# The transposed inverse of a recurrent mixer's block solve: by transposition and a ScalarE copy in place of a third product and a sum

### Which function is being tuned?

```python
def wkv7_scan(r, w, k, v, kk, a, s0, reverse):
    def step(s, inp):
        r_t, w_t, k_t, v_t, kk_t, a_t = inp
        s_kk = jnp.einsum('bhvk,bhk->bhv', s, kk_t)
        s = (s * w_t[:, :, None, :] - s_kk[..., None] * (kk_t * a_t)[:, :, None, :]
             + v_t[..., :, None] * k_t[..., None, :])
        return s, jnp.einsum('bhvk,bhk->bhv', s, r_t)
...
    s_fin, ys = lax.scan(step, s0, xs, reverse=reverse)
```

### What was edited?

In levels 1 to 5 the third product and its sum fall away. PE instead transposes the inverse of level j - 1 at level j (from 2 on), behind `cx`, into PSUM bank 3, and ScalarE copies it to `invT` behind its copy of `cx`. The product `xcx` of level j waits for that copy. At level 6, `xy` and its sum stay, and use the `invT` that was copied there.

```diff
@@ PE
                         mm = eng.matmul(bank(d, 1)[:, s], m.ct[d][j % 2][:, s], m.inv[d][:, s], start=True, stop=True)
                     mm.then_inc(pe[d].sem, pe[d].one(f"cx{j}", n))
+                    if j > 1:
+                        for h in range(4):
+                            s = slice(h * P, (h + 1) * P)
+                            mm = eng.transpose(bank(d, 3)[:, s], m.inv[d][:, s], ident)
+                        mm.then_inc(pe[d].sem, pe[d].one(f"inv_turned{j - 1}", n))
 
                 def level_xy(j, d, n):
-                    eng.wait_ge(*act[d](f"cx{j}", n))
-                    eng.wait_ge(*vec[d](f"xy{j - 1}", n))
+                    eng.wait_ge(*act[d](f"inv_turned{j - 1}" if j > 1 else "cx1", n))
                     if j < 6:
                         for h in range(4):
                             s = slice(h * P, (h + 1) * P)
                             mm = eng.matmul(bank(d, 2)[:, s], m.invT[d][:, s], m.cx[d][:, s], start=True, stop=True)
                         mm.then_inc(pe[d].sem, pe[d].one(f"xcx{j}", n))
+                        return
                     for h in range(4):
                         s = slice(h * P, (h + 1) * P)
                         mm = eng.matmul(bank(d, 3)[:, s], m.cx[d][:, s], m.invT[d][:, s], start=True, stop=True)
@@ ScalarE
                 def level_cx(j, d, n):
                     eng.wait_ge(*pe[d](f"cx{j}", n))
                     eng.activation(m.cx[d][:, :], bank(d, 1), ACT.Copy).then_inc(act[d].sem, act[d].one(f"cx{j}", n))
+                    if j > 1:
+                        eng.wait_ge(*pe[d](f"inv_turned{j - 1}", n))
+                        eng.activation(m.invT[d][:, :], bank(d, 3), ACT.Copy).then_inc(act[d].sem, act[d].one(f"inv_turned{j - 1}", n))
```

More of the change, by code:

```diff
@@ L446, in stage_rwkv @@
     PE_POINTS = (["ranks_turned", "logits", "cumulated", "rows_turned", "products", "c0"]
-                 + [f"{x}{j}" for j in range(1, 7) for x in (("cx", "xcx", "xy") if j < 6 else ("cx", "xy"))] + ["rhs", "u", "end"])
+                 + ["cx1", "xcx1"] + [p for j in range(2, 7) for p in (f"cx{j}", f"inv_turned{j - 1}", f"xcx{j}" if j < 6 else "xy6")]
+                 + ["rhs", "u", "end"])
     V_POINTS = (["logits_biased", "gates", "exclusive", "factors", "keys_turned", "masked", "c0t", "xy0"]
-                + ["state_scaled"] + [f"{x}{j}" for j in range(1, 7) for x in (("inv", "xy") if j < 6 else ("xy",))] + ["y_kept", "state_kept"])
+                + ["state_scaled"] + [f"inv{j}" for j in range(1, 6)] + ["xy6", "y_kept", "state_kept"])
     A_POINTS = (["rank_tanh", "rank_copied", "tanh", "decays_read", "decays", "queries_turned"]
-                + [f"cx{j}" for j in range(1, 7)] + ["rhs", "u"])
+                + ["cx1"] + [p for j in range(2, 7) for p in (f"cx{j}", f"inv_turned{j - 1}")] + ["rhs", "u"])
     G_POINTS = ["norm"] + [f"level{j}" for j in range(1, 7)]
```

### Where does the old version spend its time?

The page is one execution under the profiler, slowest core; times in us unless marked ns, Lnnn a source line. Parts: engine busy times, 40 slices in busy tenths (PEclk is TensorE's granted clock), DMA queues, the critical chain, the costliest instruction groups (busy, mean ns, idle before and its releaser), DMA issues. The chain is left out here.

```text
span 5804.1 us, 39401 instructions
## 1 busy us (share of the span) xinstructions
PE 3294.3 (57%) x12134; PEld 1754.5 (30%) x12134; DVE 3766.1 (65%) x7387; ACT 642.9 (11%) x1592; POOL 2768.9 (48%) x2848
## 2 busy tenths in 40 slices
PE   7978789946226053270579886788350713506226
PEld 2467626522012021020134775545110201202002
DVE  1056555498787887878530666628968878788674
ACT  0012212101000010010110122311000100001001
POOL 0022230366666666666630223115666666666665
PEclk9999899979668587695799897799685966858669
DMA  6100150599999999999961000029999999999999
GB/s 249 48 5 1 33 173 30 181 383 353 374 357 377 372 350 377 355 368 373 354 240 36 3 1 17 15 90 346 357 371 374 363 374 357 374 375 346 374 352 345
DMA packets 438180, 1483.20 MB, mean 256 GB/s; under 512 B 47514, under 2 KB 54802, under 8 KB 436306
## 3 DMA queue, kind: packets, MB, share of 16 engines
q0 software_dynamic: 368640, 1342.34, 61.0%
q1 hardware_dynamic: 69332, 138.35, 6.9%
HBM read 1466.17 MB, written 11.73 MB: 255 GB/s over the span
## 5 line engine op out<-in xcount | busy, mean ns | idle before, releaser
L1741 PE MATMUL ps<-z,o 128*128 128x512 f32 x2560 | 1292.9, 639 | 825.9 <-ACT o L1654 414.1
L1773 DVE CUSTOM_DVE_ANT_0 z<-z,ps 128x1024 f32<-128x1024 f32 x1280 | 1507.2, 1216 | 204.6 <-issue 190.4
L1596 POOL DMA_INDIRECT z<-in_peer_u,experts x1280 | 1211.5, 947 | 717.6 <-DVE state L1773 381.3
L1596 POOL DMA_INDIRECT z<-in_peer_v,experts x1280 | 1220.8, 954 | 663.2 <-issue 332.4
L1798 DVE SCALAR_TENSOR_TENSOR ps<-z,state,ps 128x1024 f32<-128x1024 f32 x630 | 809.3, 1285 | 395.5 <-DMA z<-in_peer_v,experts 322.7
L1741 PEld LDWEIGHTS ps<-z,o 128*128 128x128 f32 x2560 | 469.5, 200 | 1644.4 <-issue 1178.5
L1669 PE MATMUL ps<-const,hT 128*128 128x128 f32 x80 | 17.8, 395 | 1344.8 <-issue 1061.8
L1669 PEld LDWEIGHTS ps<-const,hT 128*128 128x128 f32 x80 | 14.4, 206 | 1350.2 <-issue 1154.2
L431 PE MATMUL ps<-w,hT 128*128 128x512 f32 (+1 forms) x960 | 365.6, 543 | 1.8 <-DVE hT L401 1.8
L1654 ACT ACTIVATE o<-const,state 128x128 f32<-128x128 f32 x640 | 230.5, 396 | 1145.8 <-PE ps L1741 567.9
L679 POOL TENSOR_TENSOR kn<-kn,neg_half 128x4 f32<-128x4 f32 x20 | 20.1, 1007 | 484.1 <-DVE kn L717 400.7
(11 more groups left out here) (363 smaller groups left out, 4649.8 us busy)
## 6 DMA issues: line engine op xcount, KB each, us to landing
w<-in_w_mod SPq DMA_DIRECT2D x12, 2048.0 KB, 8.0
gate<-in_w_mod SPq DMA_DIRECT2D x96, 256.0 KB, 3.0
w<-in_w_in SPq DMA_DIRECT2D x10, 2048.0 KB, 8.1
z<-in_peer_u,experts POOLq DMA_INDIRECT x1280
z<-in_peer_v,experts POOLq DMA_INDIRECT x1280
w<-in_peer_wq SPq DMA_DIRECT2D x8, 2048.0 KB, 9.2
w<-in_w_out SPq DMA_DIRECT2D x4, 2048.0 KB, 9.0
scores<-rows SPq DMA_DIRECT2D x8, 1024.0 KB
```

What stands on the lines that cost most here:

```text
L1596: eng.indirect_dma_start(m.ring[j % RING], None, at_layer_rows(table), bass.IndirectOffsetOnAxis(ap=m.experts[:, t % 2, k:k + 1], axis=0)) ...
L1741: mm = eng.matmul(m.ps[:, 4 + n, :], m.diag[:, (done + q) % DIAGS, :], row_j[:, n * 512:(n + 1) * 512], start=(q == 0), stop=(q == SLOTS / ...
L1773: eng.tensor_tensor_reduce(row_j, row_j, h_rows, 1.0, 0.0, ALU.mult, ALU.add, m.acts[:, k:k + 1]).then_inc(used_v, 1)
```

### How fast was the old version?

| | |
|---|---|
| time, median of 3 runs | 5806.03 us (5798.27 to 5806.11) |
| the profiled execution's own time | 5805.91 us |
| its span in the trace | 5804.1 us |
| PE (matrix products) busy | 3294.3 us, 57% |
| DVE (VectorE) busy | 3766.1 us, 65% |
| ACT (ScalarE) busy | 642.9 us, 11% |
| POOL (GpSimd) busy | 2768.9 us, 48% |
| granted TensorE clock, whole span | 0.808 of full speed |

### What happened to the run time?

The edit hardly moved the run time (+0.5%).

The changed kernel takes 5831.09 us (median of 9 runs, 5814.83 to 5848.32), against 5803.18 us (10 runs) for the kernel before on the same chip: ratio 1.005, 95% interval 1.0037 to 1.0062. It is 28 us slower. On another chip, where the kernel before takes 5771.95 us, the changed one takes 5794.62 us: ratio 1.0041, interval 1.0026 to 1.0056, 23 us.

The account below looks back on a forecast made before the run. The prediction took the mixer's serial loop of doubling levels, with no engine full, as the bound. Eighteen turns at +1.1 us (20 us) and two last turns (6 us) gave +26, less a little for overlap: 5829 us, range 5810 to 5846.

Parts of the forecast that it names:

- its terms for the longer path: Scan of both layers: 20 us from eighteen turns, 6 us from two without preparation, together +26 less a little.
- The time goes into the serial loop: Mixer's doubling levels: a serial loop with no engine full; the second ScalarE copy lies on it, 0.6 us more.
- The rival: All 20 turns: PE's and VectorE's time set the turn, 50 us less, 5756 us; chance 0.10 for faster by over 0.2%.
- The terms of a turn: Turn with preparation: level 2 +0.5, level 3 +0.4, level 4 absorbs 0.9, level 5 +0.6, level 6 +0.5; +1.1 us.
- ScalarE's second copy: On the loop ahead of the products of levels 2 to 6: 0.6 us more where nothing hides it.
- the removed sum: VectorE, 0.69 us: gates no longer behind a sum in level 3; level 4's row starts earlier and absorbs 0.9 us.
- the group of four transpositions: On PE, five groups added, about 0.5 us each; in level 6, 0.5 us ahead of the preparation's products.
- the copies: Two turns with no preparation beside them: 5 x 0.6 us each, 6 us together.

### Why the prediction hit the time, and which of its steps missed

The forecast was 5829 us, 23 us above the 5806 us of the kernel before that it started from; its terms add up to 26 us, less a little. A difference of 28 us was measured, from 5803.18 to 5831.09. The number is better than its reckoning: its terms for the longer path were 7 us too large in sum, and a second cause, worth about 7 us, was missing. That the two made up for each other is luck.

Some terms first. The mixer's scan has ten turns in each of two layers. Each builds one tile's inverse in six levels. In nine of them another tile is prepared beside it on the same engines; the last turn has no preparation. A turn is measured from one copy of the output on VectorE (`y_kept`) to the next, and is called undisturbed where it has the length of the kernel's shortest turns of its kind, to 0.02 us; TensorE's granted clock is full there. The half-clock loss is what the scan takes above the sum of its undisturbed turns (16 with a preparation and 2 last ones, in both layers).

- **The time goes into the serial loop, although PE and VectorE have less to do: right.** The loop runs from one product to VectorE's sum, to the next product, to ScalarE's copy and back. With the third product and its sum left out and nothing put in their place, an undisturbed turn fell only from 34.70 to 33.59 us, although PE's busy time in it fell by 4.3 us. In a last turn it stayed at 28.92.
- **The rival, that PE's and VectorE's busy time set the turn and the kernel gets 50 us faster: wrong**, by the same run. (The 28.05 of 32.50 us that it read are a window shorter than a turn; a whole one is 29.98 of 34.70 us, the same 86%.)
- **The terms of a turn: right in sign, and too large in sum.** Forecast +0.5 us in level 2, +0.4 in level 3, 0.9 taken back in level 4, +0.6 in level 5 and +0.5 in level 6, together +1.1 us. Measured +0.44, +0.23, -0.84, +0.49 and +0.43, together +0.75 us. The term that was most mis-sized is ScalarE's second copy: reckoned at its shown 0.60 us, while two copies in a row start 0.49 us apart (at 607.41 and 607.90 us of the changed kernel's trace), so it adds 0.49. That is 0.11 us too much in each of levels 3 and 5. In level 3 the removed sum also gave back 0.26 us, where the forecast took 0.2 off its 0.6; and the group of four transpositions adds 0.44 us in levels 2 and 6, and not 0.5. In a last turn the copies cost 5 x 0.49 = 2.44 us and not 3.0. In all the path explains 18 x 0.75 + 2 x 2.44 = 18.4 us, not 26.
- **Which part of the change costs it.** With the transpositions but without ScalarE's copies, an undisturbed turn is 35.19 us; with the copies and a single group of transpositions, at level 1, it is 34.57; with both 35.45; with neither 33.59. The transpositions alone cost 1.60 us a turn, the copies alone 0.98, both 1.86, since in levels 3 and 5 they run beside each other. PE's instruction order is the larger cost: four transpositions of 0.11 us each stand ahead of the preparation's products in levels 2 and 6, and nothing hides them. The removed product and sum give back 1.11 us (0.26 in level 3 and 0.84 in level 4, where a row of VectorE operations behind that sum sets the pace), which leaves +0.75. With the sums kept and only the products left out it was 0.50. Only in a last turn are the copies all of the cost. The forecast put the whole cost of levels 3 and 5 on the copy; there the transpositions alone would cost 0.36 us, and the copy 0.49.
- **What the forecast left out: TensorE's clock.** In some turns the granted clock is half for a short stretch (1.2 and not 2.4 GHz), mostly at level 5, behind PE's wait for VectorE in level 4. The half-clock loss was 10.2 and 8.8 us in two traces before, 16.8 and 16.1 us in two after: about 7 us of the change's cost. It grew in the turns with a preparation, from 5.8 and 7.2 us to 13.8 and 13.6. With the removed products computed again and thrown away, PE was busy 90% of an undisturbed turn and not 79%, an undisturbed turn stayed at 35.45 us, the loss in the turns with a preparation fell to 0.4 us, and the kernel from 5794.62 to 5783.94 us. That PE has less to do in the loop is thus shown to be what brings the clock down more often in these turns. The length of the wait in level 4 alone is not it: 1.92 us before, 1.48 after, 0.59 with the idle products. The Trainium skill, page "TensorE: Matmul & The Clock Gate", section "HAM oscillation — how this bites in real kernels", tells of a kernel in which waits for DMA inside a loop bring the lower clock back in every pass. This trace agrees in part: the waits here are for VectorE, and the lower clock comes back in some turns only, 8 of 16 after the change on that chip and 5 before.

So the main cause of the slower kernel is the longer path, 18.4 us, of transpositions ahead of the preparation's work on PE and of a second copy in the loop; about 7 us more are PE time at half the clock. These add up to 25 us; the rest up to the measured 28 us (23 us on the other chip) is within the scatter of the runs, 13 us wide before and 34 us wide after.

In the turns with a preparation the kernels lose the more to the clock the less PE has to do: 0.4 us at 90% busy, 5.8 and 7.2 at 86%, 13.8 and 13.6 at 79%, and 20.1 to 30.9 us in four incomplete kernels at 76 to 79%. The share alone doesn't settle it, as 79% stands for 13.8 and for 20.1. Nor does it explain the last turns: with the idle products they lost 6.2 us together, without them 3.0 and 2.5, and with copies and one group of transpositions 26.4. Where the idle time lies may matter too; no run here settles that. The incomplete kernels also compute on other values, which can't be ruled out as a part.

### What carries over to other kernels?

In a serial loop over several engines, price a change by the start-to-start distances on the loop and by what each engine's own order puts ahead of the next step; work taken from an engine that waits anyway gives back only the places where another step stood behind it, here 1.11 us of a turn for 7.9 us of work left out (five products of 0.89 and five sums of 0.69). Ask too what the work that goes away did for TensorE's clock: the changed kernel with idle products in PE's waits was 11 us faster, and the kernel before without the third product and its sum, whose path was 1.11 us a turn shorter, was 14 us slower. Where a turn repeats many times, compare the undisturbed turns of two traces first and then count the disturbed ones; the total alone would have mixed both causes, the longer path (18.4 us) and the lower clock (about 7 us).

### What did the runs show of the hardware?

- Two ScalarE copies of 128x512 from PSUM, one behind the other and each shown with 0.60 us, start 0.49 us apart; so did all 100 pairs of the kernel in which the second copy had no transposition of its own level to wait for.
- A float32 transposition of 128x128 adds 0.11 us to PE's row, an ordinary float32 product of the size 0.22 (eight matrix instructions in 0.89 us where groups follow one another without a wait). The Trainium skill, page "TensorE: Matmul & The Clock Gate", Part 4, says that a transposition's output goes to PSUM and has to be copied, by VectorE there; here ScalarE copied it, and that copy was what the last turns paid for, 0.49 us a level.
- In the scan TensorE's granted clock fell to half, 1.2 GHz, with no wait of PE longer than 1.92 us before the change and 1.48 after it: in 4 and 5 of 16 turns before (PE busy 86% of an undisturbed turn), 8 and 8 after (79%), and none with idle products in PE's waits (90%). In the worst turn it was at 0.56 of full speed on average, and the turn took 44.99 us; a last turn of the changed kernel takes 31.36.
